# Router products with the residual as the moving operand, in a fused two-block transformer kernel

## What was changed

In the router products and square sums the operands change places. Before, a half of a residual tile (128 features by 128 tokens) was loaded as weights, and 16 columns of router weights, or one column of ones for the squares, went past it. Now 32 columns of router weights (the 16 of the tile and 16 more that are not read), or 32 columns of ones, are the weights, and the 256 tokens go past them. The results lie by expert on four groups of 32 partitions of the bank: logits and square sums of the first side, then of the second. So they are copied to SBUF and transposed to tokens on the partitions after the last tile (`pe_turn_logits`, placed behind the first eight row transposes). The shift's product moves from ahead of the projection to the start of the mixer, and `pe_warm` there goes from 11 to 7 (layer 0) or 9 (layer 1). The last of layer 1's weight slots waits for the new transposes, since it covers the copy's place.

```diff
         sq_tok = [wk[:, i * 256:(i + 1) * 256] for i in range(4)]
+        by_expert = wk[:, 1024:1280]
...
             for s in range(n):
+                o = s * 128 + j * 16
                 pe.wait_ge(*at(("x", ("mix", l), s, j)))
-                for t in range(2):
-                    o = 16 * (t * n + s)
-                    pe.matmul(ps[:, o:o + 16], src[s][:, j, t * 128:(t + 1) * 128], wrs[:, s, j, :], j == s == t == 0, False, True)
+                pe.matmul(ps[64 * s:64 * s + 32, 0:256], routed[:, o:o + 32], src[s][:, j, :], j == 0, j == 7, True)
+            for s in range(n):
                 pe.wait_ge(*at(("sq", ("mix", l), s, j)))
-                for t in range(2):
-                    o = 64 + t * n + s
-                    ins = pe.matmul(ps[:, o:o + 1], sq_tok[(n * j + s) % 4][:, t * 128:(t + 1) * 128], ones[:, 0:1], False, j == 7 and s == n - 1 and t == 1, True)
-                ins.then_inc(*P.mark(("by token", l, s, j)))
+                pe.matmul(ps[64 * s + 32:64 * s + 64, 0:256], ones[:, 0:32], sq_tok[(n * j + s) % 4], j == 0, j == 7, True).then_inc(
+                    *P.mark(("by token", l, s, j)))
+
+        def pe_turn_logits(l):
+
+            n = 64 * sides_of[l]
+            ps, before = fg.take(("token logits", l), ("token logits out", l))
+            pe.wait_ge(*before).wait_ge(*at(("logits out", l)))
+            for t in range(2):
+                ins = pe.transpose(ps[:, t * n:(t + 1) * n], by_expert[0:n, t * 128:(t + 1) * 128], ident[0:n, 0:n])
+            ins.then_inc(*P.mark(("token logits", l)))
...
                 pe_stats(("mix", l, side), acc[side], [previous(l, side)])
+            pe_shift_logits(l)
...
-            pe_warm(11)
+            pe_warm(9 if l else 7)
...
-            pe_shift_logits(l)
             j = 0
             for _ in pe_dense(("m_out", l), "w_out", (l,), list(range(8)), 8, ...
...
                          mod(l, 0, side), far_room if side else wk8)
+            dve_shift_logits(l)
             two = lambda a: a.rearrange("p (t f) -> p t f", t=2)
...
             dve_jobs.finish()
-            dve_shift_logits(l)
...
-                W.begin([early, 4, 5, 6, late1, late2, 3, 7, 8], {4: mixed, 5: mixed, 6: mixed, 3: projected, 7: projected, 8: projected})
+                W.begin([early, 4, 5, 6, late1, late2, 3, 7, 8], {4: mixed, 5: mixed, 6: mixed, 3: projected, 7: projected, 8: turned_out})
...
             rows(0, 0)
+            pe_turn_logits(l)
             rows(0, 1)
...
-            act.wait_ge(*at(("by token", l, nside - 1, 7)))
-            act.activation(r4[:, 0:n], bank["logits", l][:, 64:64 + n], ACT.Sqrt, bias=sm("eps"), scale=1.0 / D).then_inc(*A.mark(("token root", l)))
+            act_copy(by_expert[0:32 * n, :], bank["logits", l][0:32 * n, 0:256], [("by token", l, nside - 1, 7)], ("logits out", l))
+            act.wait_ge(*at(("token logits", l)))
+            act.activation(r4[:, 0:n], bank["token logits", l][:, 0:64 * n].rearrange("p (i c) -> p i c", c=64)[:, :, 32], ACT.Sqrt, bias=sm("eps"),
+                           scale=1.0 / D).then_inc(*A.mark(("token root", l)))
...
-                    dve.scalar_tensor_tensor(lg[:, 16 * i:16 * i + 16], bank["logits", l][:, 16 * i:16 * i + 16], r4[:, i:i + 1], by_shift[:, s, :],
-                                             ALU.mult, ALU.add).then_inc(*V.mark(("logits out", l)))
+                    dve.scalar_tensor_tensor(lg[:, 16 * i:16 * i + 16], bank["token logits", l][:, 64 * i:64 * i + 16], r4[:, i:i + 1], by_shift[:, s, :],
+                                             ALU.mult, ALU.add).then_inc(*V.mark(("token logits out", l)))
```

More of the change, by code:

```diff
@@ L2218, in pe_moe @@
             hid = hids[l]
-            mixed, projected = (("mfL", l, last), ("mpL", l, last), ("mvL", l, last, 3)), (("by token", l, last, 7),)
+            mixed, projected, turned_out = (("mfL", l, last), ("mpL", l, last), ("mvL", l, last, 3)), (("by token", l, last, 7),), (("token logits", l),)
             early, late1, late2 = (W.slots[(W.turn + i) % 3] for i in range(3))
```

## What the kernel has to compute

```python
x_new = x + g1 * ox                      # ox: mixer output @ w_out[i]
x_new = x_new + g2 * expert_choice_ffn(modulate(x_new, norm2_g[i], sh2, sc2),
                                       w_router[i], w_gate[i], w_up[i], w_down[i])
...
def modulate(x, g, shift, scale):
    y = x * lax.rsqrt(jnp.mean(x * x, axis=-1, keepdims=True) + EPS) * g
    return y * (1.0 + scale) + shift
...
def expert_choice_ffn(h, w_router, w_gate, w_up, w_down):
    cap = EC_CAPACITY_FACTOR * n // N_EXPERTS            # 32 tokens for each expert
    logits = jnp.einsum('bnd,de->bne', h, w_router)
    aff = jax.nn.softmax(logits, axis=-1)
    g, idx = lax.top_k(aff.transpose(0, 2, 1), cap)
    xs = jax.vmap(lambda hb, ib: hb[ib])(h, idx)
    ...
```

## The kernel as it stood

| what | value |
|---|---|
| time, median of 3 runs (lowest to highest) | 2268.59 us (2268.52 to 2270.34) |
| the profiled execution's own time; its span | 2264.88 us; 2263.6 us |
| TensorE busy; VectorE; ScalarE (share of the span) | 85%; 41%; 30% |
| HBM read | 603.54 MB, 267 GB/s over the span |
| layer 0, chain of waits, the stretch with the projection | TensorE alone from 1104.66 us for 68.90 us; the routing's first step at 1173.58 us |
| layer 1, the same | TensorE alone from 1764.12 us for 36.25 us; the routing's first step at 1800.39 us |
| layer 0, transposes of the rows beside the routing | 16 records in 2.07 us |
| layer 0, two transposes of the affinities | 2 records in 0.39 us |
| layer 1, the last tile's router products and square sums (8 records) | from 1799.32 us to 1800.35 us |

### Profiler output for the unedited kernel

How to read it: one execution, slowest core, us unless ns; L and a number is a source line. 1 busy time by engine, 2 the same in 40 slices (tenths; PEclk the granted TensorE clock), 3 DMA queues, 4 the chain that set the end, 5 groups by cost and what they waited for, 6 DMA issues and landing times.

```text
span 2263.6 us, 30559 instructions
## 1 busy us (share of the span) xinstructions
PE 1924.0 (85%) x13502; PEld 1352.5 (60%) x13502; DVE 929.4 (41%) x1596; ACT 684.6 (30%) x1090; POOL 4.1 (0%) x11
## 2 busy tenths in 40 slices
PE   6899999889898999999899987878789975665656
PEld 5589999868776999966674332323256842222223
DVE  6776656657665565664432110101065511010101
ACT  5445544553524444444422100000034310000000
POOL 0000000000000000000000000000000000000000
PEclk9999999899999999999999999999999998688788
DMA  6664445341467444512226999999942689999998
GB/s 276 236 260 159 176 153 201 147 176 48 185 225 284 168 149 180 188 59 116 112 101 293 428 426 429 427 428 428 427 174 112 254 375 426 427 428 427 427 427 357
DMA packets 45076, 606.56 MB, mean 268 GB/s; under 512 B 5136, under 2 KB 5264, under 8 KB 6800
## 3 DMA queue, kind: packets, MB, share of 16 engines
q1 hardware_dynamic: 43776, 597.61, 64.8%
q0 software_dynamic: 880, 4.98, 0.7%
q10 hardware_dynamic: 288, 2.02, 0.2%
HBM read 603.54 MB, written 1.05 MB: 267 GB/s over the span
## 4 chain that ended last, share of the span: by engine, by line
PE 48%; DMA 32%; DVE 13%; ACT 6%; issue 2%; SPq 0%; DVEq 0%; ACTq 0%
PE ps L85 47%; DMA m_ring<-moe_up 11%; DMA m_ring<-moe_down 11%; DMA m_more<-moe_up 5%; DMA m_more<-moe_down 2%; DVE m_WL L94 2%; ACT m_WH L91 1%; ACT m_mix_sc L91 1%; DVE m_od_low L100 1%; DMA m_ring<-ev_in 1%; PE ps L88 1%; DMA m_more<-moe_gate 1%; DVE m_misc L103 1%; DVE m_wk L94 1%; ACT L91 1%
## 5 line engine op out<-in xcount | busy, mean ns | idle before, releaser
L94 DVE TENSOR_TENSOR m_WL<-m_ring,m_WH 128x1024 fp32r<-128x1024 f32 (+1 forms) x277 | 329.8, 1202 | 262.4 <-ACT m_WH L91 261.7
L91 ACT ACTIVATE m_WH<-m_ring 128x1024 fp32r<-128x1024 f32 (+1 forms) x277 | 282.5, 1034 | 130.9 <-PE ps L85 119.0
L85 PE MATMUL ps<-m_more,m_moe_sc 128*32 128x256 f32 (+1 forms) x1648 | 223.7, 534 | 80.3 <-DMA m_more<-moe_up 47.5
L85 PE MATMUL ps<-m_nH,m_WH 128*128 128x256 f32 x936 | 235.2, 288 | 18.7 <-ACT m_WH L91 18.7
L85 PE MATMUL ps<-m_nL,m_WH 128*128 128x256 f32 x936 | 235.0, 288 | 9.4 <-DVE m_nL L100 9.3
L85 PEld LDWEIGHTS ps<-m_more,m_moe_sc 128*32 128x32 f32 (+1 forms) x1648 | 80.2, 136 | 218.8 <-issue 96.4
L85 PEld LDWEIGHTS ps<-m_nH,m_WH 128*128 128x128 f32 x936 | 181.3, 194 | 22.4 <-ACT m_WH L91 20.5
L85 PE MATMUL ps<-m_ring,m_moe_sc 128*32 128x256 f32 (+1 forms) x1104 | 151.5, 525 | 50.5 <-DMA m_ring<-moe_up 25.9
L85 PEld LDWEIGHTS ps<-m_nL,m_WH 128*128 128x128 f32 x936 | 181.5, 194 | 13.1 <-DVE m_nL L100 12.1
L91 ACT ACTIVATE m_moe_sc<-ps 32x512 f32<-32x512 f32 (+3 forms) x86 | 40.1, 472 | 377.6 <-PE ps L85 366.3
L106 DVE COPY m_moe_sc<-ps 32x512 f32<-32x512 f32 (+1 forms) x64 | 35.2, 550 | 280.6 <-PE ps L85 279.6
(11 more groups left out here) (307 smaller groups left out, 3060.9 us busy)
## 6 DMA issues: line engine op xcount, KB each, us to landing
m_more<-moe_up SPq DMA_DIRECT2D x37, 2048.0 KB, 30.5
m_more<-moe_gate SPq DMA_DIRECT2D x33, 2048.0 KB, 30.5
m_more<-moe_down SPq DMA_DIRECT2D x28, 2048.0 KB, 30.2
m_ring<-moe_gate SPq DMA_DIRECT2D x26, 2048.0 KB, 30.5
m_ring<-ada SPq DMA_DIRECT2D x24, 2048.0 KB, 7.6
m_ring<-moe_down SPq DMA_DIRECT2D x24, 2048.0 KB, 30.5
m_ring<-moe_up SPq DMA_DIRECT2D x22, 2048.0 KB, 30.5
m_ring<-ffn_down SPq DMA_DIRECT2D x16, 1408.0 KB, 6.0
```

What stands on the lines that cost most here:

```text
L85: return Issued() if self.dry else self.e.matmul(out, lhsT, rhs, start=start, stop=stop, skip_group_check=skip)
L91: return Issued() if self.dry else self.e.activation(*a, **k)
L94: return Issued() if self.dry else self.e.tensor_tensor(*a)
```

## Expected

TensorE alone was taken to set the pace in layer 0's projection, with the routing chain behind it. Gains less added routing gave 8.7 us in layer 0 and 1.3 in layer 1: 10 us, hence 2258.6 us, range 2253 to 2264.

## Measured

The edit hardly moved the run time (-0.35%).

| | kernel before | changed kernel |
|---|---|---|
| median (lowest to highest), 7 runs each | 2269.82 us (2267.76 to 2271.86) | 2262.16 us (2256.74 to 2265.3) |
| span of the profiled execution | 2263.6 us | 2255.4 us |

The ratio is 0.9965, 95% interval 0.9954 to 0.9975: 0.35% faster, 7.7 us by the medians. 2258.6 us was predicted, with a range of 2253 to 2264 us. The two profiled spans differ by 8.2 us.

What follows compares the result with a forecast made beforehand.

Steps and rivals of the forecast that it cites:

- what is saved ahead of the experts reaches the end: Ahead of the experts: weight stream stands still until the first expert frees a slot, then never pauses; savings carry through.
- Six tiles: Projection's router products and square sums: 0.6 us a tile in both layers, saving 6.6 us in layer 0, 1.5 in layer 1.
- The last two tiles: Projection's end, where the last two tiles wait for the squares: 1.4 us saved in layer 0, about 0.2 in layer 1.
- The longer routing: Between products and routing, both layers: added copy under the first row transposes, then two transposes, together about 1.4 us each.
- The shift's product, 2.1 us in layer 0: Ahead of layer 0's projection: the 3.75 us product leaves the path, but input completion limits the gain to about 2.1 us.
- in layer 1 about 1 us: Ahead of layer 1's projection: moving the shift's product off the path gains about 1 us.
- At the mixer's start it replaces warming of like length: Mixer's start: the moved shift's product takes the place of warming of like length; no gain or loss entered in the sum.

## Review

### Why the prediction was right, and where it was not

**The main cause.** The kernel is 0.35% faster (7.7 us by the medians, 8.2 us between the profiles) because TensorE, which sets the pace from tile to tile in layer 0's projection, spends 1.03 us less on each tile's router products: the pitch of a tile went from 7.27 to 6.24 us. Four products of 256 columns start within 0.02 us of one another on four groups of 32 output columns and are through in 0.57 us; before, sixteen records at a pitch of 0.11 us took 1.70 us. With the shift's product put back in its old place, that is with the router products changed alone, the kernel still took 0.9968 of the time before (0.9957 to 0.9979). With two products on each column group, at the same number of matmuls, the pitch rose to 6.69 us, and in layer 1, where that leaves no product beside another, to 4.04 us, above the 3.76 us of the kernel before. That kernel as a whole took as long as the one before (1.0000, 0.9989 to 1.0012); of the 16.9 us by which its profiled span lies above the changed kernel's, the two projections account for 4.8 us, and the rest was found where the code is the same. The Trainium skill, "TensorEngine Tiling (Array Packing)", Key Properties, says that different tiles can load weights and multiply in parallel, and that a change of tiling mode drains the engine. The trace agrees with the first by the starts above, and fits the second without showing it by itself: a set costs 0.67 us of a tile's pitch (1.70 less 1.03), 0.21 us more than the 0.46 us of a set in the stream of the experts.

**Point by point.**

- That what is saved ahead of the experts reaches the end, because the weight stream pauses there and then never does: right. Layer 0's routing and experts took 479.5 us before and 479.7 us after, layer 1's 463.2 and 463.3 us.
- Six tiles, 6.6 us in layer 0 and 1.5 us in layer 1, with 0.6 us for a set: nearly right in layer 0 (six times 1.03 us, 6.2 us), too much in layer 1, where two products cost 0.70 us and a tile's pitch fell from 3.76 to 3.61 us, 0.9 us for six. In layer 1 the old products cost only 0.85 us, so that 0.1 us more for a set took much of the gain.
- The last two tiles, 1.4 and 0.2 us: right. From the last tile but one to the end of the products it was 3.64 us before and 2.10 us after in layer 0, 1.85 and 1.71 us in layer 1.
- The longer routing, 1.4 us each: right, 1.3 us from the last product to the root (1162.44 to 1163.72 in layer 0, 1790.78 to 1792.11 in layer 1), where it had been 0.02 us.
- The shift's product, 2.1 us in layer 0: right. With the product put back the stretch from the last transposes to the routing was 62.94 us, without it 60.87, so 2.1 us.
- **The step that failed: "in layer 1 about 1 us" for the shift's product, as a gain.** It had stood in a wait. In the changed kernel TensorE is through with the mixer's products at 1758.2 us but the last part of the projection's input is there at 1760.5, and without the 1.96 us of the shift's product it idles for 1.3 us of that. Nothing came free: the input is complete 7.35 us behind the last transposes with the product there and without it. Behind the wait the granted clock fell to 0.57 over 4 us. That cost 1.5 us: with the product put back in layer 1 alone, the clock stayed at 1.00 and the stretch was 37.48 instead of 38.96 us; with the product moved and the old router products kept, the stretch was 38.63 us against 37.15 before. So this term was a loss of 1.5 us where a gain of 1 us was forecast. It makes 2.5 of the 3.1 us between the forecast for layer 1 (1.3 us shorter) and the measured stretch (1.8 us longer); the other 0.6 us are what the six tiles brought less.
- "At the mixer's start it replaces warming of like length": the length was right, and yet 1.05 us came back there in layer 0. There too it was the clock, this time the other way. Layer 1's mixer became 0.4 us shorter, but not by the move: TensorE's first stretch there took 23.64, 23.36 and 23.25 us in three kernels with the product in its old place (the first is the kernel before), and 23.24, 23.24 and 24.42 us in three with it at the mixer's start (the first is the changed kernel). In all six it begins behind a wait with the granted clock between 0.50 and 0.63 over 2 us, and the clock comes back at different times.

The granted clock at the start of layer 0's mixer, before and after (us; busy PE, PEld, DVE, ACT, POOL; clock; DMA share; GB/s):

```profile
974.00:978.00 4.00, 4.00 (x11) 1.80 (x10) 3.90 (x11) 2.73 (x6) 0.00 (x0) 1.00 0.00 0
...
984.00:986.00 2.00, 2.00 (x6) 1.52 (x6) 2.00 (x6) 1.43 (x4) 0.00 (x0) 0.50 0.00 0
```

```profile
974.00:978.00 4.00, 4.00 (x8) 1.93 (x9) 4.00 (x11) 2.76 (x7) 0.00 (x0) 0.50 0.00 0
...
984.00:986.00 2.00, 2.00 (x11) 1.62 (x10) 2.00 (x6) 1.43 (x4) 0.00 (x0) 1.00 0.00 0
```

Before, the warming matmuls ran at full clock and ended early, TensorE waited, and the projection into keys and values began at half clock. After, the clock fell while the shift's product ran, the warming matmuls took longer and ended when the input was there, and the projection ran at full clock. It is a gain that the sum did not hold; from the second product of the mixer's statistics to the transposes it is 47.83 us before and 46.78 us after, 46.77 us with the shift's product moved alone, and 47.82 us with it put back.

The Trainium skill, "TensorE: Matmul & The Clock Gate", section "HAM oscillation — how this bites in real kernels", tells of matmuls that start at half clock because TensorE had waited for its data, and its Part 1 that the point at which the clock changes varies from run to run. The traces agree with the first: the projection into keys and values of the kernel before began at half clock behind 1.61 us of waiting. They fit the second, from kernel to kernel: the same wait in layer 1 brought the clock down in the changed kernel and in the one with the shift's product moved alone (0.57 and 0.60 over 4 us), and not in the one with two products on each column group (1.00).

**The sum.** 10.0 us were forecast: 8.7 in layer 0 and 1.3 in layer 1. Layer 0's projection gave 8.5, layer 1's lost 1.8, the mixers' starts gave 1.05 and 0.4, the rest is 0.1 us. That the total came near is in part luck: a gain of 1.05 us that was not in the sum covered part of a loss that was not in it either. The range held the time.

### What to carry to other kernels

Small products that load a wide tile as weights to pass a few columns by it are better turned round where enough of them can lie on different groups of 32 output columns: here four cost 0.67 us of a tile's pitch against 1.70, but two 0.70 against 0.85. So count how many can run side by side against the transposes that bring the result back (1.3 us): with the router products changed alone, layer 0's stretch became 6.4 us shorter and layer 1's, with two products a tile, 0.3 us longer. Before work is taken off an engine's path, look at what that engine waits for next: work that fills a wait is free, and taking it away can cost more than it was worth (here 1.5 us, where the clock then fell, which it did in two of the three kernels that left the wait open). A change of 1 or 2 us in 2260 us is read from stretches between the same marks of two traces, not from the times, when an unchanged part of the kernel moves by more.

### What the runs showed of the hardware that was not expected

- The first part of the kernel, in which nothing was changed, took 969.3 to 970.0 us in four of six profiled executions (the two kernels and four variants of them), and 974.9 and 975.1 us in the other two; in the first 100 us the granted clock was 1.00 in the four and 0.97 in the two. The changed kernel's seven times lay between 2256.74 and 2265.3 us.
- The clock's fall behind a wait does not come each time: two traces with 1.68 of 3 us busy ahead of the same matmuls show 0.57 and 1.00 in the 4 us behind.
- The clock can also fall while TensorE's rows show it busy: at the start of layer 0's mixer, with the shift's product there, TensorE was busy for 4.00 of 4 us from 970 us on, the granted clock in them was 0.87, and 0.50 in the 4 us behind. A wait of 1.2 us lies ahead in both kernels; before, where warming matmuls followed it, the clock stayed at 1.00. In its old place, in the kernel before, the same product ran at 1.00 for all its 3.75 us.
